# A two-layer hybrid decoder step on one core: seven TensorE waits, the S5 slices and the last sums placed elsewhere

## The chip, the cores and the metric

The kernel runs on one NeuronCore of a Trainium2 chip, as one program. The metric is the device time of one execution in microseconds. A profile is of one execution; the times are of others, run without it. All arithmetic is in float32.

## What is computed

One inference step of a trunk of two layers over 256 prompt tokens and 8 samples of one token each, which the kernel holds side by side as 264 columns. The model width is 1024. In short:

```python
def mixer_layer(h, ...):
    xn = rmsnorm(h, norm1_w)
    u, z, xbc, dt, q, k, v, g, gates = split(xn @ w_in)
    y_s5, s5_last = s5_mixer(u, ...)               # complex diagonal scan, 64 groups of 16 channels
    glu = gelu(y_s5) @ w_s5_out
    y_a = glu[..., :D] * sigmoid(glu[..., D:])
    xs, bs, cs = split(causal_conv_silu(xbc))      # and the last rows of the convolution
    y_ssd, ssd_s = chunked_decay_scan(cs, bs, xs * softplus(dt + bias), ...)
    y_b = gated_group_rmsnorm(y_ssd + ssd_d * xs, z) @ w_ssd_out
    y_ret, ret_s = chunked_decay_scan(rotary(q), rotary(k), v, log_gamma)
    y_c = (rms(y_ret) * silu(g)) @ w_ret_out
    merged = sigmoid(gates[0]) * y_a + sigmoid(gates[1]) * y_b + sigmoid(gates[2]) * y_c
    h = h + merged @ w_out
    h = h + square(relu(rmsnorm(h, norm2_w) @ w_mlp_up)) @ w_mlp_down
    return h, s5_last, ssd_s, conv_rows, ret_s     # the states are outputs too
# two such layers, then y = rmsnorm(h, final_norm_w)
```

For the prompt the scans start from zero; for the samples they advance the given states by one step, and those of retention and SSD (8 samples, 16 half-megabyte blocks in each layer) are read from and written back to memory.

## The kernel before

Everything stands on chip with the channels on the 128 partitions and the 264 tokens in the columns; a width of 1024 is 8 blocks (NB). Each engine has its program written out by hand in the order in which it is to run, and semaphores, counted ahead of time by `count_uses`, tie them together. TensorE's program sets the order:

- **Start.** `transposed_input` turns the tokens into channels, 8 blocks of two 128-wide transposes and one of 8 (L560, L561), into four PSUM banks in turn, so the fifth waits for ScalarE's copy of the first; ahead of the fifth stands `prep(0)[0]()` (L618), which transposes the vectors. ScalarE first issues the loads of the vectors, of S5 and of c_re (`load_c(0)`, L1105), then copies the transposes (L1059).
- **Units.** A layer is the units u, x0, x1, qk, v, g, z, s5a, s5b, gate0, reto, gate2, gate1, ssdo and wo. Most are 8 blocks of 8 k-steps, 16 matmul records a block (L687); a `before` function puts other fills between the blocks: `in_u`, `in_g` (S5's Toeplitz matrices at b = 0, L749, and outputs at b = 4), and for gate0 the sums of `group_means`.
- **Chunks.** z, ssdo, wo and the 32 chunks of the MLP (16 up, 16 down) are done by a seven-product scheme, M1, M2, M6, M5, M7, M4, M3, four k-steps each, 56 records in all (L589). M6, M7 and M3 need sums of weight quarters, which VectorE (L1775, L1777) and GpSimd (L2366, L2368) make for the next chunk, and sums of token quarters (`token_sums`, L1835 to L1838; for the MLP's hidden values GpSimd, L2470 to L2473). VectorE folds the products of a finished chunk (L1798 to L1821) and the banks come free for the next one. Inside z, `before` puts S5's second Toeplitz matrices at chunk 0 and its outputs (`s5_outputs(1)`) at chunk 2.
- **Behind z** come the short products of S5's states (L785 to L803), the retention (L828 to L860; L848 waits for VectorE's rope of L2057) and S5's GELU; behind gate0 those of the SSD (L912, L917, L834, L926): `sc`, columns of decays and weights, and `sv0` to `sv3`, transposed values, four banks in turn, which VectorE multiplies (L2143).
- **Sample states.** In s5a and s5b ScalarE's `ret_sample` makes, ahead of a block's drain (L1059), the outer products of one sample; VectorE advances the state with them (L2006, L2010) and ScalarE stores the sample before (`store_state`, a wait and a DMA, L1317) in the same `ret_sample`.
- **MLP of layer 0.** Beside it the second layer's S5 is prepared: VectorE's `slice_products` (L1744 to L1747) at chunks 12, 15, 18, 21 and `slice_blocks` (L1758, L1759) one chunk later, TensorE's `s5_input_matrices` (L655) at 15, 18, 21, 24, ScalarE's `keep_slice`.
- **End.** VectorE adds the squares (L2312, L2313), TensorE sums them with a vector of ones (L1043, L1045), ScalarE takes the root (L1588, L1589), both scale the rows, and SP issues five stores.

Each engine runs its instructions in program order, so a wait holds whatever is written behind it. SP issues the weight chunks of 1 MB (ring of four), ScalarE's own queue most other transfers.

Of the kernel before, what the change touches and what calls it, by code (L numbers as in the profile page):

```python
# [153 lines left out]

def count_uses():
    raw, drains = 0, {"act_drained": 0, "dve_drained": 0}
    banks, slots, groups = [("x_drained", b + 5) for b in range(4)], [None] * RING, 0
# [68 lines left out]
for _l in range(DEPTH):  # L226
    for _n in mixer_fills(_l):
# [13 lines left out]
                 hid_ready=UP_CHUNKS, t_up_ready=2, t_hid_ready=4, t_xn_ready=1, t_xc_ready=2, t_m_ready=2, merged=8,  # L241
# [15 lines left out]
def build_trunk(nc, t):  # L257

    ctx = ExitStack()
    with ctx:  # L260
# [216 lines left out]
        with nc.Block() as block:  # L477

            @block.sync
            def _(sp):  # L480
# [55 lines left out]
                sp.wait_ge(y_rows, 3)  # L536
                sp.wait_ge(y_rows_dve, 3)
                sp.dma_start(t["y_sample"].rearrange("b o d -> (b o) d"), ysam).then_inc(y_out, 16)
# [3 lines left out]
            def _(pe):  # L542
# [6 lines left out]
                def transposed_input():  # L549
# [3 lines left out]
                    for k in range(NB):  # L553
                        if k == 4:
                            prep(0)[0]()
                            pe.wait_ge(x_rest, 16)
                        if k >= 4:
                            pe.wait_ge(x_drained, k - 3)
                        for tb in range(2):
                            pe.transpose(banks[k % 4][:, tb * P:(tb + 1) * P], xld[:, tb, k * P:(k + 1) * P], ident)  # L560
                        pe.transpose(banks[k % 4][:, SEQ:TOK], xsld[:, k * P:(k + 1) * P],  # L561
                                     ident[0:SAMPLES, 0:SAMPLES]).then_inc(x_filled, 1)
# [97 lines left out]
                def mixer(lyr, with_prep):  # L660
# [111 lines left out]
                    def in_g(b):  # L772
                        if b == 0:
# [34 lines left out]
                    def in_z(c):  # L808
                        def before(i, k):
# [6 lines left out]
                            elif c == 2 and i == M5:  # L816
                                s5_outputs(1)
# [75 lines left out]
                    unit("gate0", xn, before=lambda b: group_means("rn") if b == 1 else None)  # L893

                    pe.wait_ge(s["dt_rows"], 4)
                    o = open_fill("sc")
                    for i, r in enumerate((DT_AC, DT_DELTA, DT_DW)):
                        for tb in range(2):
                            c = (2 * i + tb) * 16
                            pe.transpose(o[:, c:c + 16], dts[:, r, tb * P:(tb + 1) * P], ident[0:16, 0:16])  # L900
                    for b in range(NB):
                        for h2 in range(2):
# [1611 lines left out]
```

## Time and profile before

| | |
|---|---|
| median of 3 runs | 1486.62 us (1486.54 to 1488.47) |
| the profiled execution | 1489.14 us |
| its span | 1487.3 us |
| busy: TensorE, VectorE, GpSimd, ScalarE | 1458.6, 1005.0, 487.5, 466.2 us |
| DMA | 239.38 MB, mean 161 GB/s |

The profile's page gives busy times of the engines and groups of instructions by line; the waits give, for each line of TensorE, how long it stood idle ahead of that line and whose instruction released it; the timeline gives instructions one after the other, with the idle time ahead of each in brackets; the windows give the granted clock of a stretch.

### The profile page before, as it was taken

How to read it: one execution, taken by the hardware profiler on the slowest of the kernel's cores; microseconds unless marked ns; L12 is line 12 of the kernel's file. 1: busy time of each engine (PE TensorE's matmuls, PEld its weight loads, DVE VectorE, ACT ScalarE, POOL GpSimd, SP SyncE). 2: the span in 40 equal slices, each digit the busy share in tenths (PEclk: the TensorE clock that was granted, in tenths of full speed). 3: DMA queues.
4: the chain of work that ended last, by engine and by line, in shares of the span. 5: the costliest groups of instructions: out<-in, count | busy, mean ns of one | idle time of the engine just before them, and what ended most of it. 6: DMA issues, size and time to landing. Idle time of an engine off the chain costs nothing.

```text
span 1487.3 us, 25366 instructions
## 1 busy us (share of the span) xinstructions
PE 1458.6 (98%) x9910; PEld 1322.2 (89%) x9910; DVE 1005.0 (68%) x2553; ACT 466.2 (31%) x1184; POOL 487.5 (33%) x494
## 2 busy tenths in 40 slices
PE   9999999999999999999999999999999999999997
PEld 7888889888778999999998888997877889999997
DVE  4938997686666966888437559758847768664344
ACT  2244344643343022321111352454524421222001
POOL 0013822021230246665410156121213103476642
PEclk9999999999999999999999999999999999999999
DMA  9533423496476469534454334335944845555551
GB/s 260 158 107 114 145 85 114 124 286 210 134 222 211 147 187 201 164 132 155 146 167 142 114 121 137 114 96 152 321 151 150 247 158 167 161 167 169 171 170 58
DMA packets 294314, 239.38 MB, mean 161 GB/s; under 512 B 31950, under 2 KB 292926, under 8 KB 293966
## 3 DMA queue, kind: packets, MB, share of 16 engines
q1 hardware_dynamic: 209248, 197.49, 42.6%
q10 hardware_dynamic: 84948, 40.29, 10.3%
q8 instruction: 78, 1.28, 0.4%
q14 instruction: 40, 0.33, 0.1%
HBM read 216.90 MB, written 21.12 MB: 160 GB/s over the span
## 4 chain that ended last, share of the span: by engine, by line
PE 82%; DVE 12%; ACT 2%; ACTq 2%; issue 1%; DMA 1%; POOL 0%; DVEq 0%; POOLq 0%
PE psum L687 36%; PE psum L589 34%; PE psum L711 2%; ACT arena L1059 2%; PE psum L766 1%; PE psum L768 1%; PE psum L655 1%; DVE arena L1922 1%; PE psum L765 1%; DVE arena L2006 1%; PE psum L941 1%; DVE arena L1875 1%; PE psum L749 1%; PE psum L848 0%; PE psum L873 0%
## 5 line engine op out<-in xcount | busy, mean ns | idle before, releaser
L687 PE MATMUL psum<-arena 128*128 128x264 f32 x3072 | 699.2, 387 | 3.1 <-ACT arena L1059 3.1
L687 PEld LDWEIGHTS psum<-arena 128*128 128x128 f32 x3072 | 579.8, 190 | 109.1 <-ACT arena L1059 4.3
L589 PE MATMUL psum<-arena 128*128 128x132 f32 x4928 | 563.0, 276 | 5.1 <-DVE arena L1805 3.1
L589 PEld LDWEIGHTS psum<-arena 128*128 128x128 f32 x4928 | 560.2, 189 | 7.3 <-DVE arena L1805 3.3
L1059 ACT ACTIVATE arena<-psum 128x264 f32<-128x264 f32 (+15 forms) x548 | 210.2, 411 | 545.8 <-PE psum L589 213.2
L2366 POOL TENSOR_TENSOR arena<-arena 128x512 f32<-128x512 f32 x80 | 139.4, 1743 | 344.8 <-DVE arena L1775 344.8
L1059 ACT ACTIVATE arena<-arena 128x128 f32<-128x128 f32 (+2 forms) x297 | 107.1, 435 | 78.8 <-DVE arena L2304 28.6
L1775 DVE TENSOR_TENSOR arena<-arena 128x512 f32<-128x512 f32 x88 | 71.0, 807 | 57.6 <-PE psum L589 55.5
L2368 POOL TENSOR_TENSOR arena<-arena 128x512 f32<-128x512 f32 x80 | 108.0, 1351 | 0.0
L2419 POOL PARTITION_BROADCAST arena<-arena x32 | 43.0, 1343 | 180.9 <-DMA arena<-sample_rows 78.6
L2006 DVE SCALAR_TENSOR_TENSOR arena<-arena 128x128 f32<-128x128 f32 x256 | 83.0, 396 | 25.5 <-ACT arena L1059 18.0
L1777 DVE TENSOR_TENSOR arena<-arena 128x512 f32<-128x512 f32 x88 | 70.9, 806 | 3.0
L1813 DVE TENSOR_TENSOR arena<-arena,psum 128x264 f32<-128x264 f32 x64 | 27.6, 431 | 64.8 <-PE psum L589 64.1
L1062 ACT ACTIVATE arena<-psum 128x264 f32<-128x264 f32 x80 | 30.6, 390 | 111.0 <-PE psum L687 99.6
L1529 ACT ACTIVATE arena<-arena 128x528 f32<-128x528 f32 x32 | 20.7, 646 | 136.8 <-DVE arena L1821 136.8
L1821 DVE TENSOR_TENSOR arena<-arena,psum 128x264 f32<-128x264 f32 x64 | 27.6, 431 | 47.0 <-PE psum L589 46.1
L2010 DVE CUSTOM_DVE_ANT_0 arena<-arena 128x128 f32<-128x128 f32 x256 | 57.1, 290 | 1.1
L2451 POOL TENSOR_TENSOR arena<-arena 128x384 f32<-128x384 f32 x32 | 31.6, 1010 | 78.0 <-ACT arena L1443 78.0
L1922 DVE SCALAR_TENSOR_TENSOR arena<-arena 128x288 f32<-128x288 f32 x96 | 53.7, 559 | 3.4
L1805 DVE TENSOR_TENSOR arena<-arena,psum 128x264 f32<-128x264 f32 x64 | 27.3, 427 | 42.0 <-PE psum L589 37.7
L2395 POOL TENSOR_TENSOR arena<-arena 128x128 f32<-128x128 f32 x64 | 34.1, 533 | 64.2 <-DVE arena L1912 59.4
L2426 POOL PARTITION_BROADCAST arena<-arena x16 | 11.5, 718 | 103.5 <-DVE arena L2210 84.4
(277 smaller groups left out, 1371.4 us busy)
## 6 DMA issues: line engine op xcount, KB each, us to landing
arena<-in_w_in SPq DMA_DIRECT2D x80, 1024.0 KB, 5.3
arena<-in_w_mlp_up SPq DMA_DIRECT2D x32, 1024.0 KB, 5.5
arena<-in_w_mlp_down SPq DMA_DIRECT2D x32, 1024.0 KB, 5.1
arena<-in_w_s_out SPq DMA_DIRECT2D x16, 1024.0 KB, 5.6
arena<-in_state_ret ACTq DMA_DIRECT2D x16, 512.0 KB, 7.3
out_new_ret_s<-arena ACTq DMA_DIRECT2D x16, 512.0 KB, 7.1
arena<-in_state_ssd ACTq DMA_DIRECT2D x16, 512.0 KB, 5.5
arena<-in_w_ret_out SPq DMA_DIRECT2D x8, 1024.0 KB, 5.1
```

The lines of the kernel that those rows point to most:

```text
L589: mm = pe.matmul(product(i), left[:, k, :], right[:, k, :], start=opens and k == 0 and (single or i in OPENS_BANK), stop=closes and k == 3 ...
L687: mm = pe.matmul(banks[b % 4][:, 0:TOK], ring[:, c, k, (b % 2) * P:(b % 2) * P + P], rhs[:, k, :], start=(k == 0), stop=(k == 7))
L1059: return nc.scalar.activation(out, in_, ACT.Copy, scale=scale)
L1775: V.tensor_tensor(place[:, 0, :, :], quad(c, 1, 0), quad(c, 1, 1), ALU.add).then_inc(s1_ready, 1)
L1777: V.tensor_tensor(place[:, 1, :, :], place[:, 0, :, :], quad(c, 0, 0), ALU.subtract).then_inc(s2_ready, 1)
L1922: ins = V.scalar_tensor_tensor(y, xc[:, k, tap:tap + CONV_OUT], prm[:, wt:wt + 1], y, ALU.mult, ALU.add)
L2006: chain.step(V.scalar_tensor_tensor(st, st, factor(blk, b), outer[:, b % 2, blk, :], ALU.mult, ALU.add))
L2010: ins = V.tensor_tensor_reduce(outer[:, b % 2, blk, :], dec[place][:, blk, :], spread_of(n)[:, queries + blk // 2, :], 1.0, 0.0, ALU.mult, ...
L2366: G.tensor_tensor(quad(c, 1, 0), quad(c, 0, 0), quad(c, 1, 0), ALU.subtract).then_inc(s3_ready, 1)
L2368: G.tensor_tensor(place[:, 2, :, :], quad(c, 0, 1), place[:, 1, :, :], ALU.subtract).then_inc(s4_ready, 1)
L2395: G.tensor_tensor(both.rearrange("p w i m -> p w (i m)"), a8w, now, ALU.mult)\
L2419: G.partition_broadcast(spread_of(n).rearrange("p k n -> p (k n)"), arena[32 * q:32 * q + 1, o:o + NB * P]).then_inc(s["spread"], 1)
```

## The change

Nothing is computed otherwise, but for the last sum of squares, which is split between VectorE and TensorE. What is put elsewhere:

1. Start: six banks instead of four for the transposes, the vector transposes ahead of the seventh block, S5's vectors at u's block 2; ScalarE's `load_c(0)` behind the first norm.
2. The first Toeplitz matrices at g's block 1 (ScalarE's copies of them stay where they are in its order); S5's second outputs at z's chunk 1, M4, ScalarE's copies ahead of the second tanh; VectorE's copies for dt one step earlier.
3. In s5a and s5b the sample before is stored one block later.
4. `sc` and `sv0` to `sv3` between gate0's blocks 5, 6 and 7, on all three engines.
5. `token_sums` makes the second sum second and signals it by itself; M6 waits for it, M7 for the other two.
6. Layer 1's S5 slices one chunk later on TensorE and VectorE; on ScalarE the first slice is kept at the first group of the down chunks.
7. End: VectorE adds two squares and TensorE sums that beside the rest; y_sample is stored by ScalarE's queue; the sum stands ahead of the samples' transposes; the square root's table is fetched earlier.

```diff
+X_BANKS = [0, 1, 2, 3, 4, 6, 7, 3]
@@ transposed_input
                         if k == 4:
+                            pe.wait_ge(x_rest, 16)
+                        elif k == 6:
                             prep(0)[0]()
-                            pe.wait_ge(x_rest, 16)
-                        if k >= 4:
-                            pe.wait_ge(x_drained, k - 3)
+                        elif k == 7:
+                            pe.wait_ge(x_drained, 1 + X_BANKS.index(X_BANKS[7]))
@@ in_u
-                        if b == 1 and with_prep:
-                            s5_vectors()
-                        elif b == 2:
+                        if b == 2:
+                            if with_prep:
+                                s5_vectors()
@@ in_g
-                        if b == 0:
+                        if b == 1:
                             s5_toeplitz(0)
@@ in_z
-                            elif c == 2 and i == M5:
+                            elif c == 1 and i == M4:
                                 s5_outputs(1)
@@ gate0 on TensorE (ssd_columns and ssd_values are the loops that stood behind it)
-                    unit("gate0", xn, before=lambda b: group_means("rn") if b == 1 else None)
+                    def in_gate0(b):
+                        if b == 1:
+                            group_means("rn")
+                        elif b == 5:
+                            ssd_columns()
+                        elif b >= 6:
+                            ssd_values(2 * b - 12)
+                            ssd_values(2 * b - 11)
+
+                    unit("gate0", xn, before=in_gate0)
@@ first_ssdo, and alike first_wo and first_use
-                        elif i == M6 and k % 2 == 0:
-                            layer_wait(pe, lyr, "t_xc_ready", k // 2 + 1)
+                        elif i in (M6, M7) and k % 2 == 0:
+                            layer_wait(pe, lyr, "t_xc_ready", k + 1 + (i == M7))
@@ before_chunk
-                            elif n in (15, 18, 21, 24):
-                                s5_input_matrices((n - 15) // 3)
+                            elif n in (16, 19, 22, 25):
+                                s5_input_matrices((n - 16) // 3)
@@ final_transposes: ahead of the samples' transposes
+                    layer_wait(pe, DEPTH - 1, "squares_added", 3)
+                    pe.wait_ge(fin_sum, 1)
+                    for tb in range(3):
+                        rows = SAMPLES if tb == 2 else P
+                        for i in (0, 2):
+                            mm = pe.matmul(banks[2][0:rows, tb:tb + 1], sqb[:, i, tb * P:tb * P + rows], ones[:, 0:1],
+                                           start=(i == 0), stop=(i == 2))
+                    mm.then_inc(fin_filled, 1)
@@ ScalarE: outer_products, z's order, ret_sample, in_gate0
-                        if b > 0:
+                        if b > 0 and n >= 8:
                             store_state(n - 1)
...
                     z_tanh(0)
+                    keep_outputs(1)
                     z_tanh(1)
-                    keep_outputs(1)
                     load_state(0)
...
                     def ret_sample(unit_name, b):
+                        left = RET_SAMPLE_AT.get((unit_name, b - 1) if b else ("s5a", 7), 0)
+                        if left and (unit_name, b) != ("s5a", 0):
+                            store_state(left - 1)
...
+                        elif b == 5:
+                            filled(act, "sc")
+                            is_drained(copy(cols, bank("sc")[:, 0:232]), "sc")
+                            load_last_rows()
@@ ScalarE: start
-                load_c(0)
...
                 root_mean(0, rstd, "n1", D_MODEL)
+                load_c(0)
                 load_c(1)
@@ ScalarE: end
+                act.dma_start(t["y_sample"].rearrange("b o d -> (b o) d"), ysam).then_inc(y_out, 16)
@@ VectorE: token_sums
                     chain.link(V.tensor_tensor(t1, b12, b11, ALU.subtract))
+                    V.tensor_tensor(t2, b22, t1, ALU.subtract).then_inc(counted[name], 1)
                     chain.step(V.tensor_tensor(t3, b22, b12, ALU.subtract))
-                    chain.link(V.tensor_tensor(t2, b22, t1, ALU.subtract))
-                    V.tensor_tensor(t4, b21, t2, ALU.subtract).then_inc(ready, 1)
+                    layer_wait(dve, lyr, name, 2 * half + 1)
+                    chain.wait()
+                    V.tensor_tensor(t4, b21, t2, ALU.subtract).then_inc(counted[name], 1)
@@ VectorE: z's GELU, gate0, slices, squares
-                        if k == 5:
+                        if k == 4:
                             filled(dve, "dt")
...
+                        if k == 5:
+                            drained(dve, "sc")
+                            chain.step(V.tensor_tensor(vs, xc[:, 0:NB, SEQ:TOK], per_block[:, :, 0:8], ALU.mult))
+                        if k in (5, 6):
+                            ssd_values(2 * k - 10)
+                            ssd_values(2 * k - 9)
...
-                        elif n in (12, 15, 18, 21):
-                            slice_products((n - 12) // 3)
                         elif n in (13, 16, 19, 22):
-                            slice_blocks((n - 13) // 3)
+                            slice_products((n - 13) // 3)
+                        elif n in (14, 17, 20, 23):
+                            slice_blocks((n - 14) // 3)
...
+                            if j == 3 and sum_sem is None:
+                                V.tensor_tensor(sqb[:, 2, :], sqb[:, 2, :], sqb[:, 3, :], ALU.add).then_inc(fin_sum, 1)
+                                continue
```

## Rows read from the trace of the kernel before

**Rows 1.** The page: an engine's busy time, and its two costliest lines (mean ns last).

```profile
PE 1458.6 (98%) x9910; PEld 1322.2 (89%) x9910; DVE 1005.0 (68%) x2553; ACT 466.2 (31%) x1184; POOL 487.5 (33%) x494
L687 PE MATMUL psum<-arena 128*128 128x264 f32 x3072 | 699.2, 387 | 3.1 <-ACT arena L1059 3.1
L589 PE MATMUL psum<-arena 128*128 128x132 f32 x4928 | 563.0, 276 | 5.1 <-DVE arena L1805 3.1
```

**Rows 2.** TensorE's waits, whole span: us in total, times, longest.

```profile
PE psum L589 <- DVE arena L1805: 3.1, 1, 3.1
PE psum L687 <- ACT arena L1059: 3.1, 2, 1.6
PE psum L793 <- ACTq L1273: 2.1, 2, 1.1
PE psum L589 <- DVE arena L1838: 1.8, 2, 0.9
PE psum L749 <- DVE arena L1956: 1.4, 1, 1.4
PE psum L834 <- DVE arena L2143: 1.3, 2, 0.6
PE psum L828 <- ACT arena L1059: 1.1, 2, 0.8
PE psum L655 <- DVE arena L1759: 1.1, 2, 0.7
PE psum L917 <- DVE arena L2143: 1.1, 2, 0.5
PE psum L926 <- DVE arena L2143: 0.4, 2, 0.2
```

**Rows 3.** Windows: start:end us, busy by engine, then granted clock (PEclk), DMA share, GB/s.

```profile
10.00:17.00 7.00, 7.00 (x21) 4.97 (x21) 5.56 (x16) 4.15 (x13) 0.00 (x0) 0.51 1.38 235
638.00:642.00 4.00, 3.45 (x18) 3.46 (x19) 3.87 (x8) 1.46 (x3) 2.53 (x2) 0.57 0.21 74
268.00:288.00 20.00, 17.60 (x134) 15.22 (x133) 15.67 (x37) 10.52 (x24) 0.00 (x0) 1.00 0.35 98
```

**Rows 4.** TensorE's timeline, the start: start us, us, instruction, idle before it.

```profile
9.32 0.32 PE L618 MATMUL psum<-arena 120*128 120x120 f32 x1 [0.62 <-DMA arena<-in_final_norm_w]
12.41 5.99 PE L687 MATMUL psum<-arena 128*128 128x264 f32 x16
```

**Rows 5.** ScalarE's timeline, the start.

```profile
24.08 5.09 ACTq L1112 DMA_DIRECT2D arena<-in_state_s_re  x2
36.14 0.26 ACT L1142 ACTIVATE arena<-arena 128x64 f32<-128x64 f32 x1 [1.52 <-DVE arena L1668]
```

**Rows 6.** VectorE's timeline, behind z in layer 0.

```profile
269.42 0.50 DVE L2020 SCALAR_TENSOR_TENSOR arena<-arena 128x264 f32<-128x264 f32 x1 [0.38 <-ACTq L1273]
276.72 1.02 DVE L2057 TENSOR_TENSOR arena<-psum,arena 128x384 f32<-128x384 f32 x2
```

**Rows 7.** ScalarE's timeline, s5a in layer 0.

```profile
306.70 0.39 ACT L1059 ACTIVATE arena<-psum 128x264 f32<-128x264 f32 x1 [9.07 <-DVE small L2010]
```

**Rows 8.** ScalarE's timeline, gate0 in layer 0.

```profile
350.37 0.39 ACT L1062 ACTIVATE arena<-psum 128x264 f32<-128x264 f32 x1 [3.18 <-PE psum L687]
```

**Rows 9.** Timelines of VectorE and TensorE, ssdo's first chunks in layer 0.

```profile
492.69 0.42 DVE L1805 TENSOR_TENSOR arena<-arena,psum 128x264 f32<-128x264 f32 x1
...
487.02 3.17 PE L589 MATMUL psum<-arena 128*128 128x132 f32 x26 [0.92 <-DVE arena L1838]
```

**Rows 10.** Lines L1744 and L1758 (ns min/median/max), and GpSimd's timeline.

```profile
L1744 DVE TENSOR_TENSOR arena<-arena x8: 685/696/1764, 61.3 to 692.1; 128x512 f32<-128x512 f32 x8
...
L1758 DVE TENSOR_TENSOR arena<-arena x16: 684/692/1767, 63.9 to 701.7; 64x512 f32<-64x512 f32 x16
...
629.98 1.76 POOL L2470 TENSOR_TENSOR arena<-arena 128x528 f32<-128x528 f32 x1
```

**Rows 11.** SP's timeline, the last store.

```profile
1484.26 0.45 SPq L538 DMA_DIRECT2D out_y_sample<-arena  x1
```

More of the change, by code:

```diff
@@ L891, in group_means, with ssd_columns, ssd_values @@
                         close_fill(mm, name)
[L893 to L908 removed]
+                    def ssd_columns():
+                        pe.wait_ge(s["dt_rows"], 4)
+                        o = open_fill("sc")
+                        for i, r in enumerate((DT_AC, DT_DELTA, DT_DW)):
+                            for tb in range(2):
+                                c = (2 * i + tb) * 16
+                                pe.transpose(o[:, c:c + 16], dts[:, r, tb * P:(tb + 1) * P], ident[0:16, 0:16])
+                        for b in range(NB):
+                            for h2 in range(2):
+                                hd = 2 * b + h2
+                                mm = pe.matmul(o[64 * h2:64 * h2 + 64, 96 + 17 * b:96 + 17 * b + 17],
+                                               ident[0:HEADS, hd:hd + 1].to_broadcast([HEADS, HEAD_DIM]), dts[:, DT_RHS, 0:17],
+                                               start=True, stop=True)
+                        close_fill(mm, "sc")
+                    def ssd_values(i):
                         o = open_fill(f"sv{i}")
@@ L1040, in final_transposes @@
                     mm.then_inc(y_filled, 1)
-                    pe.wait_ge(fin_sum, 1)
-                    for tb in range(2):
-                        pe.matmul(banks[2][:, tb:tb + 1], sqb[:, 0, tb * P:(tb + 1) * P], ones[:, 0:1],
-                                  start=True, stop=True)
-                    pe.matmul(banks[2][0:SAMPLES, 2:3], sqb[:, 0, SEQ:TOK], ones[:, 0:1], start=True, stop=True)\
-                      .then_inc(fin_filled, 1)
                 transposed_input()
@@ L1827, in combine, with token_sums @@
                     fold_last(q, n, at)
-                def token_sums(x, ts, half, ready):
+                def token_sums(x, ts, half, lyr, name):
                     pick = slice(2 * half, 2 * half + 2)
@@ L2122, in mixer, with ssd_values @@
                     dve.wait_ge(s["gates_m"], PER_LAYER["gates_m"] * lyr + 8)
-                    for k in range(NB):
-                        unit_drained(dve, lyr, "gate0", k + 1)
-                        V.scalar_tensor_tensor(m_[:, k, :], zr[:, k, :], 1.0, m_[:, k, :], ALU.add, ALU.mult)\
-                            .then_inc(s["gates_m"], 1)
-                    drained(dve, "sc")
                     per_block = cols[:, 96:232].rearrange("p (k n) -> p k n", k=NB)
-                    chain.step(V.tensor_tensor(vs, xc[:, 0:NB, SEQ:TOK], per_block[:, :, 0:8], ALU.mult))
-                    for i in range(4):
+                    def ssd_values(i):
                         filled(dve, f"sv{i}")
@@ L2143, in mixer @@
                         is_drained(V.tensor_tensor(half_of(vw), src, weight(2), ALU.mult), f"sv{i}")
+                    for k in range(NB):
+                        unit_drained(dve, lyr, "gate0", k + 1)
+                        V.scalar_tensor_tensor(m_[:, k, :], zr[:, k, :], 1.0, m_[:, k, :], ALU.add, ALU.mult)\
+                            .then_inc(s["gates_m"], 1)
+                        if k == 5:
+                            drained(dve, "sc")
[3 more added lines that the diff above has]
+                            ssd_values(2 * k - 9)
                     def masked_scores(gg):
@@ L2336, in _ @@
                     mlp(lyr, chain, None if last else prep(lyr + 1, chain),
-                        fin_squares if last else nxt["squares"], fin_sum if last else nxt["square_sum"])
+                        fin_squares if last else nxt["squares"], None if last else nxt["square_sum"])
                 dve.wait_ge(fin_root, 1)
```

61 lines of the change are left out of this document (26 added, 35 removed).

## The prediction

> **What bounds the kernel now.** I read the page's busy times first, then the waits of TensorE, then its timeline around each wait, and last, in each place, the engine named there. TensorE is busy 1458.6 of 1487.3 us [rows 1], so nothing but its own work and 28.7 us of gaps makes the time. The work is of two kinds: a unit's block of 16 matmul records, 699.2 / 3072 x 16 = 3.64 us, and a chunk of 56 records, 563.0 / 4928 = 0.114 us each, 6.4 us [rows 1]. The waits show the gaps by line: most lines stand there with "2", once in each layer, and a few with "1" [rows 2]. The windows show what the gaps alone don't: the granted clock was 0.51 from 10 to 17 us and 0.57 from 638 to 642 us [rows 3], that is, the lower of the two levels (1.2 GHz) for nearly all of 7 us and for most of 4. By the matmul windows elsewhere it is 1.00. The change removes no matmul, so its gain can only be gaps and slow stretches.
>
> **Start.** TensorE waited 0.62 us for the vector load ahead of the fifth transpose, and block 0 of u took 5.99 us in the slow stretch [rows 4] where 3.64 is usual. After the change all transposes but the last need no copy to be done, and the vector transpose moves behind six of them, so the 0.62 goes. The slow stretch cost (1 - 0.51) x 7 = 3.4 us. The ends: 0.6 if it stays as long, 0.6 + 3.4 = 4.0 if the clock doesn't fall. The nearest row is the stretch at 638, which cost 0.43 x 4 = 1.7 [rows 3]; with it the gain is 0.6 + 3.4 - 1.7 = 2.3. I don't count the 0.6, since block 0 now comes so early that its weights may be what is late: **1.7**.
>
> The change also moves ScalarE's two loads of c_re from before the transposes' copies to behind the first norm. There two issues took 5.09 us, for S5's states [rows 5], so two more cost between nothing and 5.1. ScalarE's Sin behind these issues waited 1.52 us for VectorE [rows 5], so that much of a delay is hidden and 5.1 would be late by 3.6. I take nothing, and the 3.6 is a rival (below).
>
> **First Toeplitz matmuls one block later.** The 1.4 us wait of L749 stands once [rows 2]; in layer 1 there is none. A block of 3.64 us now lies ahead of it: **1.4**. S5's outputs, three blocks on, still come after ScalarE's copies of it. Were that cover gone, the wait would only move there.
>
> **S5's outputs earlier in z.** They go from chunk 2's M5 to chunk 1's M4, 40 records or 4.6 us earlier, and ScalarE's copies of them go in front of the second tanh. The waits for those copies, 2.1 at L793 and 1.1 at L828 in both layers [rows 2], lose their cause. But VectorE is next: from the fold that ends z it runs through the second half of the GELU arguments and the dt copies to L2057 at 276.72, with a single 0.38 us of waiting at its head [rows 6], and TensorE's retention outputs need L2057. With the dt copies one step later or earlier that chain is as long. So only the 0.38 comes back, twice: **0.8**; the rest of the gap collects further down. The ends: 0, if the copies collide with the tanh, and 2.1 + 1.1 = 3.2.
>
> **State stores one block later in s5a and s5b.** ScalarE waited 9.07 us for VectorE's advance of the sample's state (L2010) before it could store it, and with it the drain of TensorE's bank came late [rows 7]; TensorE lost 3.1 us in two waits at L687 [rows 2]. With the store put behind the next block's drain the drain no longer waits: **3.1**. Each store issues one DMA on ScalarE's queue; it leaves one block, 3.64 us, later, and the state buffer it empties comes free that much later. The last store falls to s5b, where ScalarE's drains are ahead of TensorE's need too. The ends: 0 and 3.1.
>
> **ssd columns and values inside gate0.** Behind gate0 TensorE waits three times for VectorE's L2143, 1.3 + 1.1 + 0.4 us in both layers [rows 2]. The fills are now between blocks 5, 6 and 7. There ScalarE waits 3.18 us a block for TensorE [rows 8], and VectorE likewise, and the two value pairs of a block are four products of 512 columns (0.69 each for such a size [rows 10]), 2.8 us, under 3.64 + the fills' own time: **2.8**. The ends: 2.8, and 0 if VectorE is late for block 7.
>
> **Token sums.** M6 waits for t2 only, and t2 comes before t3. The 0.9 us at L1838, in both layers [rows 2], goes at M6; but the next chunk's M2 waits for the fold L1805, which began at 492.69 and took 0.42 [rows 9], and VectorE has no gap ahead of it. Chunk 0's 48 records left and the 8 of chunk 1's M1 start at 487.02 [rows 9], so M2 comes at 487.02 + 56 x 0.114 = 493.4 against 493.1. Of the 0.9 only 0.3 is real: **0.5** for both layers. M7's wait is new: its sums are two VectorE additions behind t2, and it stands 8 records (0.9 us) behind M6, about as long. The ends: 0 and 1.8.
>
> **S5's slices one chunk later.** L1744's products take 0.69 us, but up to 1.76 [rows 10]: those at 629 to 636 us, while GpSimd was making the hidden sums (L2470, 1.76 at 629.98 [rows 10], the first of four). These four made the fold L1805 late, TensorE waited 3.1 [rows 2], and the clock fell (1.7, above). One chunk later the products come when GpSimd has gone: 3.1 + 1.7. What is late next: the last slice's blocks now follow a chunk with a down projection's sums, where the third's did before, with 0.4 at L655 (1.1 less 0.7) [rows 2]; I take 0.5 for the longer chain of sums there and 0.2 for what is left at chunk 15: 3.1 + 1.7 - 0.5 - 0.2 = **4.1**. The ends: 0 (it collides again) and 4.8. VectorE's products with two SBUF inputs share a port with GpSimd that is held for a whole instruction, says the Trainium skill ("SBUF — State Buffer", Who interferes with whom); by that rule the slowing follows the hidden sums wherever they are, and the second slice, now beside the last hidden sums, would be the one slowed. In the trace of before that second slice's blocks (L1758) took up to 1.76 there [rows 10] with no TensorE wait, since in the down chunks a fold comes only every fourth chunk.
>
> **Tail.** The last sum of squares leaves VectorE and becomes three more small matmuls; one VectorE addition goes, and y_sample's DMA no longer stands behind four others on SP, each 0.45 to issue [rows 11]. **0.3**, between 0 and 0.5.
>
> **Sum.** 1.7 + 1.4 + 0.8 + 3.1 + 2.8 + 0.5 + 4.1 + 0.3 = 14.7. The profiled execution took 1489.14 (its span 1487.3 and 1.84 around it), so 1474.4 by it; the median of the runs is 2.5 less, and against 1486.62 it is **1471.9 us**, which I forecast.
>
> **The rivals.** (a) *The c loads delay VectorE.* VectorE runs without a gap from the Sin to L1759, for which TensorE already waits 0.7 at L655 [rows 2]. Late by 3.6 [rows 5], that wait becomes 4.3, longer than the gap at 638 behind which the clock fell, and costs 1.7 more: 1471.9 + 3.6 + 1.7 = 1477.2. For it: these issues were already slow at 24 us. Against: two issues more may be given the room that the early loads took. 18%. (b) *The clock doesn't fall at the start:* 1471.9 - (4.0 - 1.7) = 1469.6. 15%. (c) *The slices collide again*, by the port: the 4.1 goes, 1476.0. 7%. (d) *VectorE and ScalarE are the bound in s5a or gate0*, and the change doesn't do there what it says: 3.1 + 2.8 lost, 1477.8. 7%. (e) *The other side:* behind z TensorE runs short products with little behind them; it was busy 17.60 of 20 us at a granted 1.00 [rows 3]. With the waits regrouped into one longer gap before L848 the clock could fall for the rest of that stretch: each of the 17.6 us doubles, in both layers, 35. It decides from a fall of 15 us in all: 1471.9 + 35 = 1507 at the worst. For it only the gaps at the start and at 638, of which the latter was 3.1 long; the regrouped one here is at most 1.4 by the terms above. 3%. The forecast itself: 50%.
>
> **How the numbers follow.** The forecast's own terms reach from about -2.5 (z, token sums and slices at their best) to +4 (s5a or z at 0). With (a), (b), (c) and most of (d) the range is **1467.5 to 1478.5**, which leaves out the far ends of (a) and (d) and all of (e). A measurement of this kernel can tell about 0.2%, 3 us. Faster by more: all but (e) and what joins several losses, 0.94; within: (c) and (d) together with (a), 0.03; slower: 0.03.
>
> **What would show it.** Right: L749, L793, L917, L834 (behind gate0) and the 3.1 at L589 are gone from TensorE's waits; L655 in the MLP holds about 0.9; L848 about 1.4 in both layers; the granted clock at 638 is 1.00; L687's two waits are gone. Wrong: L655 at about 66 us over 2 (a); L1744 at 1.8 with a TensorE wait behind it (c); a wait for ScalarE or VectorE inside gate0 (d); a granted clock of 0.5 near 280 us (e). The sum falls if TensorE's gaps are still over 20 us.

## The result

The changed kernel is faster, by less than forecast: 1479.95 us against 1488.14 us, medians of eight executions each on the same chip, 8.2 us apart. The ratio on record is 0.9938 with a 95% interval of 0.9928 to 0.9949, that is 9.2 us (7.6 to 10.7) where 14.7 were forecast. The median of 1479.95 lies above the stated range, which ended at 1478.5 and was set against a median of 1486.62 before. The eight executions lie between 1477.36 and 1484.04 us, those of the kernel before between 1486.54 and 1491.6. The profiled execution of the changed kernel took 1477.76 us, its span 1475.6, which is 11.7 us under the span before; it is one of the shorter ones.

The page of the changed kernel, the lines that answer to [rows 1] (columns as there):

```profile
PE 1454.8 (99%) x9916; PEld 1320.7 (90%) x9916; DVE 1008.4 (68%) x2552; ACT 466.0 (32%) x1184; POOL 487.9 (33%) x494
...
L688 PE MATMUL psum<-arena 128*128 128x264 f32 x3072 | 697.9, 386 | 0.3 <-DMA arena<-in_w_in 0.3
L590 PE MATMUL psum<-arena 128*128 128x132 f32 x4928 | 562.5, 275 | 1.8 <-DVE arena L1828 1.3
```

TensorE's waits, answering to [rows 2] (a line number of the changed kernel is mostly higher, by up to 34: L656 is L655 before, L590 is L589, L688 is L687):

```profile
PE psum L656 <- DVE arena L1782: 5.2, 2, 4.3
PE psum L849 <- DVE arena L2082: 3.0, 2, 1.5
PE psum L590 <- DVE arena L1828: 1.3, 3, 0.7
PE psum L829 <- DVE arena L2070: 1.2, 2, 0.6
...
PE psum L954 <- POOL arena L2485: 0.7, 2, 0.3
PE psum L750 <- issue: 0.5, 1, 0.5
PE psum L688 <- DMA arena<-in_w_in: 0.3, 1, 0.3
```

Nearly all of [rows 2] is gone: L749's wait in g, L793, the 3.1 us at the fold, the two waits for ScalarE at L687, and the three behind gate0. Of what stands there instead, two waits were named ahead of time: 0.85 at L656 for the slices and 1.5 in each layer at the retention outputs (L849). A wait at chunk 15 was named with 0.2 and came with 0.73, and the 0.5 at L750 was not named. The top line holds the wait at x0's fifth block, which only rival (a) had: 0.73 before, 4.34 now, in TensorE's timelines of both:

```profile
66.55 1.97 PE L655 MATMUL psum<-arena 128*128 128x128 f32 x16 [0.73 <-DVE arena L1759]
...
66.17 3.26 PE L656 MATMUL psum<-arena 128*128 128x128 f32 x16 [4.34 <-DVE arena L1782]
```

The windows, answering to [rows 3] (the granted clock is the third number from the right):

```profile
10.00:17.00 7.00, 6.69 (x31) 5.62 (x31) 5.28 (x17) 3.21 (x11) 0.00 (x0) 1.00 1.32 230
66.00:71.00 5.00, 4.83 (x23) 4.50 (x24) 4.04 (x8) 2.40 (x4) 0.00 (x0) 0.66 0.00 0
638.00:642.00 4.00, 3.69 (x32) 3.69 (x33) 3.87 (x7) 1.46 (x3) 2.30 (x2) 1.00 0.76 255
```

In this execution the stretches at the lower clock at the start and behind the fold's wait are gone, and a new one, (1 - 0.66) x 5 = 1.7 us of loss, follows the new wait. TensorE's busy time leaves 1475.6 - 1454.8 = 20.8 us of the span; over 20 was the forecast's own sign that its sum falls.

**Where the 11.7 us came from.** TensorE's work stands in the same order stage by stage, so the stages can be measured between the same matmuls in both timelines. Each time below is the distance between the starts of the first matmul of each, in the first profile of either kernel:

| stage | before | after | gain | forecast |
|---|---|---|---|---|
| start, to x1's first S5 fill (L711, L712 after) | 98.63 | 99.92 | -1.29 | 1.7 |
| to s5a, layers 0 and 1 (Toeplitz, z, retention) | 188.96, 187.49 | 187.60, 186.98 | 1.87 | 2.2 |
| s5a to gate0's group sums | 62.67, 62.76 | 60.90, 60.89 | 3.64 | 3.1 |
| gate0's group sums to the scores behind it (L941, L954 after) | 37.55, 37.55 | 35.25, 35.26 | 4.59 | 2.8 |
| to the MLP's chunk 10, in layer 1 to the last wait | 220.09, 358.34 | 220.05, 358.29 | 0.09 | 0.5 |
| MLP's chunk 10 to layer 1's x1 (the slices) | 224.75 | 221.78 | 2.97 | 4.1 |
| from the last wait to the end | 8.5 | 8.7 | -0.2 | 0.3 |
| sum | | | 11.7 | 14.7 |

All parts but the start together gave 13.0 of the 13.0 that they were forecast to give, with errors that cancel; the start gave -1.3 in place of 1.7. Most other executions of the changed kernel were longer still, and the experiments had to say by what.

### The profile page after: what moved, and what is told of

Same layout as the page of the kernel before. It is cut to its first block, busy times and chain, and to the rows that moved or that the text cites. A ratio compares the mean times of both kernels' runs of the same rounds, so it can differ in the third digit from the quotient of the medians.

```text
span 1475.6 us, 25400 instructions
## 1 busy us (share of the span) xinstructions
PE 1454.8 (99%) x9916; PEld 1320.7 (90%) x9916; DVE 1008.4 (68%) x2552; ACT 466.0 (32%) x1184; POOL 487.9 (33%) x494
## 4 chain that ended last, share of the span: by engine, by line
PE 89%; DVE 6%; ACTq 1%; issue 1%; ACT 1%; DMA 1%; POOL 0%; SPq 0%; DVEq 0%; POOLq 0%
PE psum L688 42%; PE psum L590 36%; PE psum L712 2%; PE psum L767 1%; PE psum L769 1%; PE psum L656 1%; PE psum L874 1%; PE psum L766 1%; PE psum L954 1%; DVE arena L1900 1%; DMA arena<-in_w_in 1%; PE psum L750 1%; DVE arena L2031 1%; PE psum L849 1%; DVE arena L2244 0%
## 5 line engine op out<-in xcount | busy, mean ns | idle before, releaser
L688 PE MATMUL psum<-arena 128*128 128x264 f32 x3072 | 697.9, 386 | 0.3 <-DMA arena<-in_w_in 0.3
L688 PEld LDWEIGHTS psum<-arena 128*128 128x128 f32 x3072 | 578.5, 190 | 104.8 <-issue 1.9
L590 PE MATMUL psum<-arena 128*128 128x132 f32 x4928 | 562.5, 275 | 1.8 <-DVE arena L1828 1.3
L590 PEld LDWEIGHTS psum<-arena 128*128 128x128 f32 x4928 | 559.0, 189 | 4.6 <-DVE arena L1828 2.3
L1828 DVE TENSOR_TENSOR arena<-arena,psum 128x264 f32<-128x264 f32 x64 | 27.3, 427 | 42.6 <-PE psum L590 38.5
```

Source lines behind the costliest of these rows:

```text
L590: mm = pe.matmul(product(i), left[:, k, :], right[:, k, :], start=opens and k == 0 and (single or i in OPENS_BANK), stop=closes and k == 3 ...
L688: mm = pe.matmul(banks[b % 4][:, 0:TOK], ring[:, c, k, (b % 2) * P:(b % 2) * P + P], rhs[:, k, :], start=(k == 0), stop=(k == 7))
```

## The experiments

Every kernel was timed beside the kernel before on one chip; those of a group share it.

### The start: four kernels on one chip

The changed kernel again:

> The changed kernel as it is, run beside the next three on one chip, so that they can be compared with it. Theory A (its waits are those of its trace: 4.34 us at x0's fifth block, 13.6 us of gaps in all) expects a profile with the same gaps to 0.1 us and a time 9 to 11 us under the kernel before. Theory B (the spread of its eight runs, 1477.4 to 1484.0, comes from stretches at the lower clock that differ from run to run) expects a second profile to show a half-speed stretch at another place, or none, with the gaps unchanged.

Measured: 1480.6 us (1472.66 to 1483.02), ratio to before 0.9922 (0.9900 to 0.9943). Two of the six executions took 1472.66 and 1474.78 us, the other four 1480.42 to 1483.02, so a distance from their median is a rough measure; for the next three kernels the distance by the ratios is given beside it. The profiled execution (1474.78) had a different start, in ScalarE's timeline and in TensorE's:

```profile
32.67 0.76 ACTq L1138 DMA_DIRECT2D out_new_conv_s<-in_state_conv  x1
...
34.76 0.26 ACT L1157 ACTIVATE arena<-arena 128x64 f32<-128x64 f32 x1
```

```profile
63.10 1.97 PE L656 MATMUL psum<-arena 128*128 128x128 f32 x16 [1.29 <-DVE arena L1782]
```

In the first profile ScalarE's last issue of that chain took 3.27 us and the Sin (L1157, a sine for S5's factors, which VectorE's chain waits for) came at 37.85; its timeline, and under it VectorE's:

```profile
20.14 4.44 ACTq L1120 DMA_DIRECT2D arena<-in_s_c_im  x1
...
33.26 3.27 ACTq L1138 DMA_DIRECT2D out_new_conv_s<-in_state_conv  x1
...
37.85 0.26 ACT L1157 ACTIVATE arena<-arena 128x64 f32<-128x64 f32 x1
```

```profile
38.14 0.20 DVE L1706 TENSOR_TENSOR arena<-arena 128x32 f32<-128x32 f32 x1 [3.49 <-ACT arena L1157]
```

Both theories hold in part. Most waits behind x0 are the same to 0.02 us, but the one at x0 is 1.29 us, with no stretch at the lower clock behind it, where it was 4.34 with one. At the end of layer 0's s5b there are two waits that the first profile didn't have, 0.3 us for a drain and this one at gate0's group sums (more on it below):

```profile
PE psum L890 <- DVE arena L2136: 0.6, 1, 0.6
```

So the start is not one number: it hangs on how long single issues take. Why some take several us is not shown.

One edit in it, the c_re loads back where they were:

```diff
                 load_s5()
+                load_c(0)
                 for k in range(NB):
...
                 root_mean(0, rstd, "n1", D_MODEL)
-                load_c(0)
                 load_c(1)
```

> The changed kernel with ScalarE's two c_re loads back in front of the transposes' copies; all else as changed. Theory A (ScalarE's DMA issues behind the first norm, 17.5 us long after the change against 10.3 before, make the Sin late: VectorE stands idle 3.49 us for it, and TensorE pays 4.34 us at x0's fifth block and a half-speed stretch of 1.5 us of loss) expects VectorE's wait for the Sin near 0, TensorE's wait near 4.34 - 3.49 = 0.9, no half-speed stretch behind it, and about 5 us less than the changed kernel. Theory B (the queue of transfers is full until 40 us whatever stands first, so the issues end as late as now) expects the wait to stay over 3 us and the time within 1 us of the changed kernel.

Measured: 1473.89 us (1472.62 to 1477.74), ratio 0.9891 (0.9874 to 0.9907): 6.7 us less than the changed kernel beside it by the medians, 4.6 by the ratios. In ScalarE's timeline the Sin waits for VectorE again, not the other way round, and TensorE waits 0.33 us at x0:

```profile
32.18 0.26 ACT L1157 ACTIVATE arena<-arena 128x64 f32<-128x64 f32 x1 [1.56 <-DVE arena L1691]
...
62.58 1.97 PE L656 MATMUL psum<-arena 128*128 128x128 f32 x16 [0.33 <-DVE arena L1782]
```

Theory A holds; theory B falls.

The other way to the same end, with the loads left behind the norm and the Sin put ahead of the rest:

```diff
                 load_c(1)
+                sines()
                 load_states()
                 load_rest()
-                sines()
```

> The changed kernel with the Sin issued behind the c loads, ahead of the loads of the states and the rest; all else as changed. Theory A (the Sin is late because it stands behind the issues) expects the Sin at about 33 us instead of 37.85, VectorE's wait for it at 0.3 or less, TensorE's wait at x0's fifth block near 0.9, no half-speed stretch there, and about 5 us less than the changed kernel. Theory B (what is late is VectorE's own chain or a transfer that it needs) expects no change. A third case: the states, issued 5 us later, come late for their transposes at about 53 us; then a wait stands there instead.

Measured: 1472.66 us (1472.29 to 1474.76), ratio 0.9882 (0.9868 to 0.9897), 7.9 us less than the changed kernel by the medians, 6.0 by the ratios. ScalarE's timeline, and TensorE's at x0:

```profile
31.84 0.26 ACT L1157 ACTIVATE arena<-arena 128x64 f32<-128x64 f32 x1 [4.29 <-DVE arena L1691]
31.84 0.86 ACTq L1127 DMA_DIRECT2D arena<-in_state_s_re  x2
...
62.30 1.97 PE L656 MATMUL psum<-arena 128*128 128x128 f32 x16 [0.77 <-DVE arena L1782]
```

The Sin is 6 us earlier, and the wait at x0 is 0.77 us. The c loads' issues are as slow as before (one took 4.45 us), the states' loads are issued later than ever, and nobody waits for them. So it is the Sin's place in ScalarE's order, and not the transfers, that the time hung on. The start's stage, to L712, now takes 94.38 us, against 98.63 and 96.85 in two profiles of the kernel before: with the Sin in time the other changes of the start do gain, 2.5 to 4.3 us, and 1.9 against an old start without a fall of the clock (96.27, in the next kernel).

And the whole start as before, the rest as changed (banks in turn, vectors ahead of the fifth block, S5's vectors at block 1, c_re first):

> The changed kernel with all of its start as before (banks in turn of four, vector transposes ahead of the fifth block, S5's vectors at block 1, c_re loads first); the other parts as changed. Theory A (the start's gain of 4.0 us ends at x0's fifth block, where VectorE is late, and the half-speed stretch that follows turns it into a loss: 98.63 against 99.92 us at the first matmul of line 711 or 712) expects this to be 1.3 us faster than the changed kernel. The forecast's own term (the start gains 1.7 us) expects it 1.7 us slower.

Measured: 1474.22 us (1473.96 to 1476.03), ratio 0.9893 (0.9879 to 0.9907): 6.4 us less than the changed kernel by the medians, 4.3 by the ratios. The direction is that of theory A, the size is three to five times its 1.3, and the forecast's term falls. In this execution the old start had no stretch at the lower clock (1.00 from 10 to 17 us) and reached L711 at 96.27 us; the changed one reached it at 99.92 in its first profile, at 95.19 in its second and at 100.15 in its third.

### Both kernels once more, and single parts on their own

> The kernel before, profiled a second time. Theory C (the half-speed stretch at the start does not come in every execution: with the old start put back into the changed kernel, TensorE waited only 0.31 us ahead of line 618 and block 0 ran at the full clock) expects either the same stretch from 10 to 17 us, or none with block 0 of u at 3.7 to 3.8 us and a span about 3 us shorter. Theory D (the stretch belongs to the old start) expects it again, 3.4 us of loss. The stretch at 638 us, 1.7 us of loss behind a wait of 3.1 us, is expected by both.

Measured: a span of 1487.1 us. Theory C holds, the stretch is no fixed property of the start, as the windows show (columns as above):

```profile
10.00:17.00 7.00, 7.00 (x28) 5.26 (x29) 5.42 (x17) 3.81 (x14) 0.00 (x0) 0.76 1.39 234
636.00:642.00 6.00, 4.88 (x43) 4.88 (x44) 5.80 (x10) 1.46 (x3) 3.03 (x2) 1.00 0.25 87
1038.00:1042.00 4.00, 4.00 (x11) 3.13 (x12) 3.97 (x25) 2.71 (x10) 1.00 (x2) 0.57 0.93 258
```

At the start it lost half as much as in [rows 3]. Behind the wait of 3.1 us at 637 us the clock did not fall at all, which both theories had expected, and it fell in layer 1's s5a, behind a wait of 2.56 us.

> The changed kernel, profiled a third time. Theory A in its later form (the issues behind the first norm end between 33.4 and 36.5 us, by how long the full queue holds single issues, and the Sin is late by 0.4 to 3.5 us with them) expects TensorE's wait at x0's fifth block to be VectorE's wait for the Sin plus 0.8 to 0.9 us, and a half-speed stretch behind it only where it is over 3 us. Theory B (the spread of the times has another cause) expects a long execution with a short wait there.

Measured: 1480.48 us, span 1478.4. VectorE waited 3.00 us for the Sin and TensorE 3.88 at x0 (3.00 + 0.88), with 1.7 us of half clock behind it: as theory A has it. It showed one thing more, at the end of layer 1's s5b, in VectorE's timeline and in TensorE's:

```profile
1065.89 1.71 DVE L2031 SCALAR_TENSOR_TENSOR arena<-arena 128x128 f32<-128x128 f32 x8 [0.77 <-DMA arena<-in_state_ret]
```

```profile
1071.05 3.81 PE L688 MATMUL psum<-arena 128*128 128x264 f32 x16 [0.95 <-ACT arena L1077]
...
1076.09 0.63 PE L890 MATMUL psum<-arena 128*32 128x264 f32 x2 [0.66 <-DVE arena L2136]
```

A state's load landed late, and with it VectorE's advance, the last store, ScalarE's drain and gate0's group sums. By the stages this cost 62.08 - 60.89 + 36.54 - 35.26 = 2.5 us. The second profile had 1.8 of it in layer 0, the first none. Three other versions had it too, in layer 1: 1.9 us with the c_re loads back where they were, 1.7 with the slices back, 1.1 with the scores early. So it stands in five of ten profiles with the stores moved; in the four with the old stores, and the old gate0 with them, gate0's stage took 37.54 to 37.55 us each time. That the later stores use up the margin is read from this and was not tested alone.

The start alone, put into the kernel before:

> The kernel before with the start alone changed (banks, order of the transposes, S5's vectors, c_re loads behind the first norm). Theory A (the loads behind the norm take back what the transposes gain, and more in executions with the half-speed stretch at x0) expects a median from 1 us faster to 4 us slower than before, and a spread of 8 us or more. The forecast's term expects 1.7 us faster.

Measured: 1493.05 us (1491.47 to 1495.97), ratio 1.0034 (1.0022 to 1.0046): 3.3 to 6.9 us slower than before, at the far end of theory A's range or beyond it. The forecast's term falls here too. In the profile VectorE waited 2.96 us for the Sin, TensorE 3.90 at x0, and the clock was 0.57 from 65 to 69 us:

```profile
37.87 0.20 DVE L1687 TENSOR_TENSOR arena<-arena 128x32 f32<-128x32 f32 x1 [2.96 <-ACT arena L1146]
...
65.99 3.36 PE L659 MATMUL psum<-arena 128*128 128x128 f32 x16 [3.90 <-DVE arena L1763]
```

The start's stage took 99.47 us, 0.8 more than in the first profile of before and 2.6 more than in the second. That is not the whole 3.6 us between this span and the first: 1.6 lie in the slices' stage, where the clock was 0.57 for 8 us and not for 4, and 1.0 in layer 1's s5a. So the time overstates what the start alone costs. The spread is 4.5 us, not 8.

The slices back at chunks 12 and 13, in the version with the Sin first:

```diff
-                        elif n in (13, 16, 19, 22):
-                            slice_products((n - 13) // 3)
+                        elif n in (12, 15, 18, 21):
+                            slice_products((n - 12) // 3)
```

(with the blocks, TensorE's matrices and ScalarE's copies likewise).

> The version with the Sin first (r3_sin_first), with layer 1's S5 slices where they were before, on all three engines. If they cost what the forecast says (TensorE's wait of 3.1 us at chunk 12's fold, 1.7 us of half clock behind it, against 0.7 and 0.5 us after the move), this is 4.1 us slower than r3_sin_first, with the wait and the half-speed stretch back at about 633 us. If the collision with GpSimd's hidden sums only moves, the two are equal.

Measured: 1476.84 us (1475.43 to 1482.69), 4.2 us over the 1472.66 of the version with the Sin first, though that was in the first group. The profile shows what is the slices' own: 224.99 us from chunk 10 to layer 1's x1 where 221.77 stood, 3.2 of the 5.1 by which its span is longer; 1.7 more is a late state in layer 1. The wait (3.09 us) and the half clock are back, beside GpSimd's hidden sums; TensorE's wait, the timelines of VectorE and GpSimd, and the window behind the wait:

```profile
PE psum L590 <- DVE arena L1828: 3.6, 3, 3.1
```

```profile
619.58 1.41 DVE L1767 TENSOR_TENSOR arena<-arena 128x512 f32<-128x512 f32 x1
620.90 1.80 DVE L1768 TENSOR_TENSOR arena<-arena 128x512 f32<-128x512 f32 x1
```

```profile
620.40 1.76 POOL L2504 TENSOR_TENSOR arena<-arena 128x528 f32<-128x528 f32 x1
```

```profile
630.00:634.00 4.00, 4.00 (x23) 4.00 (x22) 3.93 (x6) 1.46 (x3) 0.95 (x1) 0.57 0.00 0
```

### The other parts, on the version with the Sin first

> The version with the Sin ahead of the states' loads again, so that the next three can be compared with it on one chip: about 16 us under the kernel before, a wait of 0.8 us at x0's fifth block and no half-speed stretch ahead of the end.

Measured: 1473.48 us (1472.67 to 1474.16), ratio 0.9889 (0.9875 to 0.9904), 0.77 us of wait at x0; the next three are held against it. The clock fell behind the last wait, from 1463 us on.

Stores and gate0 as before (`store_state` back in `outer_products`; columns and values behind gate0 on all three engines):

> The version with the Sin first, with the state stores in s5a and s5b and the SSD's columns and values behind gate0 as before. By the forecast's terms (3.1 for the stores, 2.8 for gate0) it is 5.9 us slower than the version with the Sin first, with waits of 1.5 to 2.6 us in each s5a and 0.5, 0.6 and 0.2 us behind each gate0. If VectorE or ScalarE had taken over as the bound there (rival d), it is within 2 us of it. If a half-speed stretch follows the wait in s5a, as it did in layer 1 of the second profile of the kernel before, it is some 1.4 us more.

Measured: 1481.07 us (1479.99 to 1485.5), ratio 0.9945 (0.9930 to 0.9961): 7.6 us slower, near the forecast's 5.9 and the 1.4 of a half-speed stretch. Rival (d) falls. That the sum comes out is partly luck, as the profiled execution shows, the longest of the six and 13.0 us longer in span. TensorE waited 2.08 and 2.42 us in the two s5a, as its waits show, and the clock fell behind both (the window of the first):

```profile
PE psum L688 <- ACT arena L1068: 4.5, 2, 2.4
...
303.00:307.00 4.00, 4.00 (x12) 3.08 (x11) 3.97 (x25) 2.83 (x10) 1.00 (x2) 0.57 0.88 244
```

With that the stages from s5a to gate0's group sums took 4.0 and 4.3 us more. Gate0 took 37.55 and 37.54 us against 35.25 and 35.31: 2.3 us in a layer, though the three waits add up to 1.38.

VectorE's first two masked scores ahead of the last GELU argument (the loop's later half behind it as before):

```diff
+                        if k == 6:
+                            masked_ret_scores(0)
+                            masked_ret_scores(1)
```

> The version with the Sin first, with VectorE's two first masked retention scores made ahead of the last GELU argument instead of behind it. If the 1.5 us at TensorE's first retention output, in both layers, hangs on VectorE's order as the forecast says (the gap behind z collects there), it shrinks by 1 to 1.5 us in each layer, and the later scores may cost 0.5 us of it again: 1 to 3 us less. If it hangs on the copies of the transposed values or the chain as a whole, nothing changes.

Measured: 1471.8 us (1470.64 to 1475.78), ratio 0.9886 (0.9869 to 0.9904). Against 1473.48 that can't be told from no change by the times, but the stage can: from L804 to s5a 17.21 and 17.22 us where 18.14 and 18.13 stood, 0.9 less in each layer. Of TensorE's waits, the one of 1.5 us became

```profile
PE psum L849 <- DVE arena L2068: 0.3, 2, 0.2
PE psum L849 <- DVE arena L2084: 0.3, 2, 0.2
```

So the gap behind z hung on VectorE's order, as the forecast said. By its median this is the shortest of the kernels here, but not clear of the version with the Sin first.

Toeplitz matrices, outputs and dt copies as before:

> The version with the Sin first, with S5's Toeplitz matrices, outputs and dt copies in g and z as before. By the forecast's terms it is 1.4 + 0.8 = 2.2 us slower than the version with the Sin first: the wait of 1.4 us in g is back, and the waits behind z are 1.0, 0.8, 0.4 and 0.2 us in place of 0.6 and 1.5. If the whole of the old waits behind z had gone to the time, it would be 1.4 + 3 us slower.

Measured: 1474.29 us (1474.07 to 1476.97), ratio 0.9901 (0.9886 to 0.9915): 0.8 us slower by the medians, with intervals that overlap. By the stages, x1 to s5a took 189.00 and 187.50 us against 187.58 and 186.97, 1.95 in all: the forecast's 2.2, and not the 4.4 of the other reading. The old waits of 1.0, 0.8, 0.4 and 0.2 us are back.

## Why the prediction was wrong

**The step that failed** is the sentence on the c_re loads: "I take nothing, and the 3.6 is a rival". The sum took the start at +1.7; the stage lost 1.3 us in the first profiles of both kernels. Where the Sin was put in time again, by either of two edits, the time fell by 4.6 to 7.9 us; the start alone, put into the kernel before, made it 3.3 to 6.9 us slower. What happened is rival (a), at its place (the Sin, x0's fifth block) and with its own sign (L655, now L656, over 2 us). It had a chance of 18%, and it was the usual case: three of four profiled executions with the loads behind the norm and the Sin behind them had a wait of 3.9 to 4.3 us there. The reason for it stood in the rows: two issues took 5.09 us [rows 5], and two more were put ahead of the same Sin. The reason against it, that the room given free by the early loads would serve them, was argued from nothing in the trace; after the change one c_im issue took 4.44 us of its own.

**Its price was right in part by luck.** Rival (a) had 3.6 us late and 1.7 of half clock; VectorE waited 3.49 us, and 1.7 of half clock came. But the issues, forecast at up to 5.1 us more, took 7.2 more (from 10.3 to 17.5 us), and began 4.0 us earlier. The Sin came 1.7 us later than before (37.85 against 36.14), and x0's fifth block 0.4 us earlier: what was lost is the lead that TensorE had won, and the half clock on top. The total of (a), 1477.2 us or 0.9937 of the 1486.62 before, is also nearer to the measured 0.9938 than its terms are, as the next paragraphs show.

**The rivals were taken as exclusive.** Rival (b), no half clock at the start, came along with (a) in the same execution: 1.7 - 5.3 + 2.3 = -1.3 is the start's stage as measured. The difference of the two spans, 11.7, is this and 13.0 from parts whose errors cancel. (b) is no fixed gain either: the second profile of before lost 1.7 and not 3.4 there, and one version with the new start (Toeplitz and z as before) lost 1.7 too. A term that is bounded by a later wait can't add what it saves ahead of that wait: TensorE was 1.85 us earlier at u, and 4 us earlier at x0, and stood there for VectorE. The 0.73 us of wait at L655 [rows 2] said that x0 was already VectorE's. The start's gain could only be what VectorE's chain gained.

**Slices: right in kind, 1.1 short.** 2.97 in the profile, 3.2 in that of the experiment. The 0.2 left at chunk 15 were 0.73. The half clock behind the old wait, counted whole, came in the first profile of before and not in the second, where the stage took 223.35 us: 1.6 us is the gain without it. That "GpSimd has gone" is not so either: three of the first four products still took 1.67 to 1.78 us, beside the last hidden sum and the weight sums behind it, and the second slice's four took 1.77 to 1.80 beside weight sums and the next hidden sums, with no wait of TensorE. The first of each four, in VectorE's timeline:

```profile
630.80 1.67 DVE L1767 TENSOR_TENSOR arena<-arena 128x512 f32<-128x512 f32 x1
...
647.82 1.77 DVE L1767 TENSOR_TENSOR arena<-arena 128x512 f32<-128x512 f32 x1
```

The Trainium skill ("SBUF — State Buffer", Who interferes with whom) states that a VectorE instruction with two SBUF inputs contends with a GpSimd instruction that reads SBUF; the trace agrees, since the slow products stand beside GpSimd's weight sums as well as its hidden sums. The slowing was not removed, then. The cost went down because the fold behind it (L1828) now makes TensorE wait 0.73 us and not 3.12; which part of VectorE's order did that was not tested.

**gate0: 2.8 forecast, 4.6 measured.** The steps were right and the waits alone were counted. Waits of 1.38 us cost 2.3 us a layer. The list counts idle time from the end of the record before, but without a wait the records overlap: a short one lasts 0.27 us, and the next starts 0.11 behind its start. For the wait of 0.63 in layer 0 of before the two starts lie 0.90 apart, so 0.79 is lost, and the records behind a wait are a little longer:

```profile
382.11 0.67 PE L834 MATMUL psum<-arena 128*128 128x256 f32 x2 [0.63 <-DVE arena L2143]
```

**Stores: 3.1 forecast, 3.6 in the profile.** In before this place took up to 65.40 us (second profile, layer 1) with the clock's fall, so the change gains more in some executions. It gives some back: the last store's margin in s5b, which the forecast took as safe, is used up when a state lands late, 1.8 and 2.5 us in two profiles of three. The first profile has none of this, but it has the late Sin at its full size, so the late Sin is not what made other executions longer than it. The late state explains the third profile (1478.4 us of span against 1475.6). The longest executions, up to 1484.04 us, were not profiled, and what made them is open.

**Toeplitz and z: 2.2 forecast, 1.9 measured.** In g the 1.43 are gone, but 0.54 came back at L750 in z. The list names no releaser for it; VectorE's copy of the next factors (L1981) ends 0.11 us before. The forecast looked three blocks on for what is late next, and not at the same fill's second half. Behind z the waits collected at L849, 1.52 us, as forecast (1.4).

**Token sums: 0.5 forecast, 0.09 measured.** M6 no longer waits, and TensorE waits 0.27 us for the fold instead: the fold came no earlier in the stage, so VectorE's chain was itself the bound.

**Tail: 0.3 forecast, -0.2 measured.** The root starts 2.08 us behind the last wait in both. y_sample is issued 0.5 us earlier from ScalarE, and the end came no sooner: 3.7 us pass from that issue to the end, where 3.0 did. The Trainium skill says that issuing from several engines saves only the issuing engine's time ("DMA: Bandwidth & Descriptors", Issuing engines are not separate DMA queues); the trace agrees, since 0.5 us of issue time was saved and none of the end.

**Rival (e)** did not come: the clock was at 1.00 behind z in both layers of every profile.

## What to carry to other kernels

When a transfer's issue is moved, read which instruction of the same engine stands behind it and who waits for that one; a row that shows a slow issue there is the likeliest price, not an outer bound. A saving ahead of a wait that already exists is worth nothing until the engine waited for is earlier too, so follow each gain to the next wait, however short that is. And measure stages between the same instructions in several profiles: sums of listed waits missed 0.9 us in 2.3 here, and the first profile of each kernel was 1.0 and 2.2 us from its median of eight, in opposite directions.

## What the runs showed of the hardware that was not expected

- The third DMA issue on ScalarE's queue behind the norm took 4.1 to 4.6 us (4.61 in the kernel before, 4.44 in the changed one, 4.45 with the Sin first), whether it loaded c_im or a state, where most of its neighbours took 0.36 to 0.65. A later one, the convolution's rows, took 3.2 to 3.3 us in three of four profiles with all the c loads and the states' loads between the norm and the Sin, and 0.76 in the fourth: 2.5 of the 3.1 us by which the Sin moved between the first two. The Trainium skill ("DMA: Bandwidth & Descriptors", Issuing engines are not separate DMA queues) calls an engine's time to start a transfer usually small beside the transfer; here it was 4.4 us beside a median of 11.6 from issue to landing for those two c_im loads.
- A fall of the clock to the lower level (1.2 GHz) does not follow from the length of the wait ahead of it alone. It came behind waits of 4.34, 3.90, 3.88, 2.42 and 2.08 us; behind 3.12 at 638 us in one profile of the kernel before and not behind 3.10 at the same place in the other; and in layer 1's s5a behind 2.56 in the second profile of the kernel before and not behind 2.56 in the start alone (1.00 from 1043 to 1047 us). At the start it fell in both profiles of before, for 3.4 and 1.7 us of loss, not in the one execution of the old start in the changed kernel, and once with the new start.
- A TensorE wait of 0.2 to 0.6 us in the list cost about 0.3 us more than it shows, in gate0.
